# Storing the last set of a gate table in four parts, and reordering the loads between the up and the down products

## The chip, the cores and the metric

The kernel runs on one core of a Trainium2 chip. The metric is the device time in microseconds of one execution; lower is better.

## The reference, cut to what matters

The reference is one layer of a diffusion backbone over 384 tokens (128 context, 256 latent) of width 2048: a token mixer, then an expert mixer (`peer`). Only the expert mixer matters here. Each token picks 8 heads x 16 experts out of 16384 and gets a gate for each:

```python
def block(args):
    xb, ib, gb = args
    act = jax.nn.gelu(jnp.einsum('nd,nhkd->nhk', xb, eu[ib]))
    return jnp.einsum('nhk,nhkd->nd', act * gb, ev[ib])
```

`eu` and `ev` are the expert matrices of 16384 x 2048 float32 numbers each, `ib` the chosen indices and `gb` the gates.

## The kernel before, in words

The 256 latent tokens are computed densely: `expert_u` and `expert_v` are each read whole as 128 blocks of 128 x 2048 numbers (1 MB), the activation of every expert is computed for every latent token, and a dense gate table that is zero for experts not chosen selects. The 128 context tokens are computed by gathering the chosen rows, one row per token in each of 128 gathers (1 MB) for each matrix.

The stage before the change's place makes the gate table in four sets of 64 tokens (`GT`). TensorE builds it in PSUM, ScalarE copies it into `stage`, a buffer of two halves in `work`, and when a set is complete `store_set` (line 2012) stores the half into `gate_table` in HBM, [128, 128 keys, 64 tokens] float32. In HBM a key's 64 numbers of a set are 256 B in a row, so a set is 16384 pieces of 256 B, 4 MB. The half is next written two sets later. The fourth set lies in `stage[:, 1]`. The whole of `work` is used again afterwards: keys 64 to 127 of that half are where `v_raw[0]` and `v_raw[1]` lie (the landing buffers of `expert_v` blocks 0 and 1), keys 0 to 31 are `vg[2]` and keys 32 to 63 `vg[3]` (two of the four buffers of gathered `expert_v` rows).

Beside the table go the up products: 144 in all with the query ones (`M_DOWN`), of which the last 40 (`REST`, from product 104, `M_REST`) run in a stage of their own after the last set has been stored: 36 in a hardware loop (3 turns of 12) and 4 written out. For each of them SyncE loads a block of `expert_u` into one of three buffers (`load_fixed`, line 1873, and `rest`), ScalarE copies it to `whi` (line 2053; `keep_half`, line 1968, goes ahead of it and the gelu, line 2055, behind it), VectorE subtracts to get `wlo` (line 2466), TensorE multiplies (lines 1861 and 1862), and the activation of 128 experts for 256 tokens, 128 KB, is stored to `act_table` in HBM. VectorE also takes one gathered row block of `u_rows` per product (`dot`, line 2469), and GpSimd issues the next gather when it has (line 2286). SyncE issues the stores of activations in the loop (line 1910); the last five are issued by ScalarE (`spill_own`, line 2062), each right after its gelu.

Then the down products: 128 blocks of `expert_v` (`down`, lines 2247 to 2249), which SyncE loads into four buffers (line 1887), with the gates and activations of two blocks read back from the two tables by `groups` (lines 1914 and 1916), and 128 gathers of `expert_v` rows by GpSimd, which VectorE weighs (line 2505).

The order around the change is written out by hand, per engine. SyncE, behind its loop, loads the last up block (product 143), waits until all four sets have landed and until the first activations have (`L1923` in the rows is the wait on the sets, `L1933` the one on the last activation stores), reads the first group, loads `expert_v` blocks 0 and 1, reads the second group, then loads blocks 2 and 3 as buffers come free. GpSimd, behind the last gather of `u_rows`, waits for all four sets and starts to gather rows of `expert_v`. Each engine runs its list in order, so an instruction that waits, or whose issue is held, holds all behind it on that engine.

Of the kernel before, what the change touches and what calls it, by code (L numbers as in the profile page):

```python
# [38 lines left out]
PAIRS = DA // P  # L39
# [5 lines left out]
NK = 128  # L45
# [114 lines left out]
def build_program(nc, x_t, c_t, cols_in, tables_in, spread_in, w_ada, w_in, w2a2, w_s, b_s, state_t, w_out, w_query,  # L160
# [9 lines left out]
    with ctx:  # L170
# [1365 lines left out]
        with ExitStack() as n_scope, nc.Block() as block:  # L1536
            spread = stack_right(n_scope, "spread2", [16, PAIRS * P])
            inv = stack_right(n_scope, "inv2", [16, T])
            gn_mean, gn_dev = sem("gn_mean"), sem("gn_dev")
# [276 lines left out]
        fa_mask, fb_mask, fa_act = sem("fa_mask"), sem("fb_mask"), sem("fa_act")  # L1816
        table_done, staged = sem("table_done"), sem("staged")
        stage_out = [sem("stage_out0"), sem("stage_out1")]
        ug_landed, ug_used = [sem(f"ug_landed{r}") for r in range(UG)], sem("ug_used")
        vg_landed, vg_used = [sem(f"vg_landed{r}") for r in range(4)], sem("vg_used")  # L1820
        v_landed = [sem(f"v_landed{r}") for r in range(4)]
# [47 lines left out]
        with nc.Block() as block:  # L1869
            @block.sync  # L1870
            def _(sp):
                def load(r, src):
                    sp.dma_start(u_raw[r], src).then_inc(w_landed[r].sem, 16)

                def load_fixed(m):
                    if m >= M_SCAT + 3:
                        sp.wait_ge(w_low[(m - 3) % 2].sem, (m - 3) // 2 + 1)
                    elif 2 <= m < M_SCAT + 2:
                        sp.wait_ge(w_low[m % 2].sem, m // 2)
                    if m < M_PRE:  # L1880
                        kind, n = mix_of(m)
                        load(raw_at(m), (w_query if kind == "q" else expert_u)[n])
                    else:
                        load(raw_at(m), expert_u[m - NQ])

                def load_v(b, r):
                    sp.dma_start(v_raw[r], b.rearrange("i (k c) -> i k c", k=KD)).then_inc(v_landed[r].sem, 16)

                def spill(g):
                    sp.wait_ge(u_out.sem, g + 1)  # L1890
                    sp.dma_start(act_table[:, g, :], act_f[:, g % 2]).then_inc(spilled[g % 2].sem, 16)

                sp.dma_start(keys[:, :, :].rearrange("p (h s) k -> p h s k", s=2), keys_t).then_inc(keys_landed.sem, 16)
                sp.dma_start(x_kept, x[:, :, :]).then_inc(x_saved.sem, 16)
                for m in range(2, M_REST + 3):
                    load_fixed(m)
                    for done in ([m - 3] if m < M_SCAT + 2 else [m - 4] if m >= M_SCAT + 3 else []):
                        if M_PRE <= done:
                            spill(done - NQ)
                        elif 0 <= done and mix_of(done)[0] == "u":  # L1900
                            spill(mix_of(done)[1])

                def rest(it):
                    for n in range(TURN_OF):
                        sp.wait_ge(w_low[n % 2].sem, it * (TURN_OF // 2) + (M_REST // 2 + 1 + n // 2))
                        load(raw_at(M_REST + 3 + n),
                             expert_u[bass.ds(it * TURN_OF + (U_REST + 3 + n), 1)].rearrange("o p k c -> (o p) k c"))
                        sp.wait_ge(u_out.sem, it * TURN_OF + (U_REST - 1 + n + 1))
                        r_ = (U_REST - 1 + n) % 2
                        sp.dma_start(act_table[:, bass.ds(it * TURN_OF + (U_REST - 1 + n), 1), :].rearrange("p o t -> p (o t)"),  # L1910
                                     act_f[:, r_]).then_inc(spilled[r_].sem, 16)

                def groups(r, at):
                    sp.dma_start(gate_in[:, r].rearrange("p e t -> p (e t)"),
                                 gate_table[:, bass.ds(at, 2), :].rearrange("p e t -> p (e t)")).then_inc(gate_landed[r].sem, 16)
                    sp.dma_start(act_in[:, r].rearrange("p e t -> p (e t)"),
                                 act_table[:, bass.ds(at, 2), :].rearrange("p e t -> p (e t)")).then_inc(gate_landed[r].sem, 16)

                with sp.Fori(0, TURNS) as it:
                    rest(it)  # L1920
                load_fixed(M_DOWN - 1)
                for r in range(2):
                    sp.wait_ge(stage_out[r].sem, 16 * (SETS // 2))  # L1923
                    sp.wait_ge(spilled[r].sem, 16 * 2)
                groups(0, 0)
                load_v(expert_v[0], 0)
                load_v(expert_v[1], 1)
                groups(1, 2)
                for r in range(2):
                    sp.wait_ge(w_low[r].sem, M_DOWN // 2)  # L1930
                    load_v(expert_v[2 + r], 2 + r)
                for r in range(2):
                    sp.wait_ge(spilled[r].sem, 16 * (NK // 2))  # L1933

                def down(it):
                    for n in range(4):
                        if n % 2 == 0:
                            j = n // 2
                            sp.wait_ge(act_split.sem, it * 2 + (j + 1))
                            groups(j, it * 4 + (2 * j + 4))  # L1940
                        sp.wait_ge(w_low[n % 2].sem, it * 2 + (M_DOWN // 2 + 1 + n // 2))
                        load_v(expert_v[bass.ds(it * 4 + (4 + n), 1)].rearrange("o i d -> (o i) d"), n)

                with sp.Fori(0, NK // 4 - 1) as it:
                    down(it)
                sp.wait_ge(ug_used.sem, SLOTS)
                sp.wait_ge(x_saved.sem, 16)
                sp.dma_start(x[:, :, :], x_kept).then_inc(x_back.sem, 16)
                for k in range(0, KD, 4):
                    sp.wait_ge(added_back.sem, 4 + 2 * (k // 4 + 1))  # L1950
                    sp.dma_start(y_out[:, k:k + 4, :], x[:, k:k + 4, :]).then_inc(stores_y.sem, 16)
                sp.wait_ge(stores_y.sem, 16 * (KD // 4))

            @block.scalar
            def _(act):
# [55 lines left out]

                def store_set(s):
                    act.wait_ge(staged.sem, GT // 4 * (s + 1))
                    act.dma_start(gate_table[:, 0:NK, s * GT:(s + 1) * GT], stage[:, s % 2]).then_inc(stage_out[s % 2].sem, 16)

                for n in range(UPRE):
                    gelu(M_PRE + n, U_PRE + n)
# [39 lines left out]
                with act.Fori(0, TURNS) as it:  # L2057
                    for n in range(TURN_OF):
                        rest(it, n)
                def spill_own(g):  # L2060
                    act.wait_ge(u_out.sem, g + 1)
                    act.dma_start(act_table[:, g, :], act_f[:, g % 2]).then_inc(spilled[g % 2].sem, 16)

                spill_own(NK - 5)
                for n in range(REST - TURNS * TURN_OF):
                    rest(TURNS, n)
                    spill_own(NK - 4 + n)
                    if n == 2:
                        act.wait_ge(gated_.sem, 1)
                        nc.scalar.activation(act_hi[:, 0], by_tile(act_in[:, 0]), ACT.Copy).then_inc(act_high.sem, 1)  # L2070
# [212 lines left out]
            @block.gpsimd  # L2283
            def _(pool):
                def gather(rows, s, buf, landed):
                    nc.gpsimd.indirect_dma_start(out=buf, out_offset=None, in_=rows,  # L2286
                                                 in_offset=bass.IndirectOffsetOnAxis(ap=idx[:, s:s + 1], axis=0)
                                                 ).then_inc(landed.sem, 16)

                def gather_u(s):  # L2290
                    if s >= UG:
                        pool.wait_ge(ug_used.sem, s - UG + 1)
                    gather(u_rows, s, ug[s % UG], ug_landed[s % UG])

                for m in range(2, M_SCAT):
                    low_of(pool, nc.gpsimd, m)
                    h = (m - 1) // PER_HEAD - 1
                    if (m - 1) % PER_HEAD == 0 and 1 <= h < PKH:
                        pool.wait_ge(idx_ready.sem, 1)
                        pool.wait_ge(x_saved.sem, 16)  # L2300
                        for n in range(2):
                            gather_u(2 * (h - 1) + n)
                pool.wait_ge(idx_ready.sem, 2)
                for s in range(EARLY_DOTS, SLOTS):
                    gather_u(s)
                pool.wait_ge(stage_out[0].sem, 16 * (SETS // 2))
                pool.wait_ge(stage_out[1].sem, 16 * (SETS // 2))
                for s in range(SLOTS):
                    if s >= 4:
                        pool.wait_ge(vg_used.sem, s - 3)  # L2310
                    gather(v_rows, s, vg[s % 4], vg_landed[s % 4])
# [326 lines left out]
```

## Time and profile before

| what | us |
|---|---|
| runs: median, lowest, highest (3 runs) | 3013.83, 3012.21, 3022.41 |
| span of the profiled execution, first to last instruction | 3007.2 |
| median run less that span | 6.6 |
| TensorE busy, share of the span | 94% |
| VectorE, ScalarE, GpSimd busy | 72%, 41%, 28% |

The profiled execution's own time is given as its span; the time of a run also holds what lies before the first instruction and behind the last one. Times in the rows are microseconds from the first instruction, unless marked ns. PE is TensorE, PEld its weight loads, DVE VectorE, ACT ScalarE, POOL GpSimd and SP SyncE; a q behind the name is the engine's own queue, which issues DMAs. In rows of a timeline a start and a duration stand ahead, and in brackets what the engine idled before it and what ended that. In windows, the DMA share is the mean busy share of the 16 DMA engines; it can read slightly over 1 when they are full.

### The profile page before, as it was taken

How to read it: one execution, taken by the hardware profiler on the slowest of the kernel's cores; microseconds unless marked ns; L12 is line 12 of the kernel's file. 1: busy time of each engine (PE TensorE's matmuls, PEld its weight loads, DVE VectorE, ACT ScalarE, POOL GpSimd, SP SyncE). 2: the span in 40 equal slices, each digit the busy share in tenths (PEclk: the TensorE clock that was granted, in tenths of full speed). 3: DMA queues.
4: the chain of work that ended last, by engine and by line, in shares of the span. 5: the costliest groups of instructions: out<-in, count | busy, mean ns of one | idle time of the engine just before them, and what ended most of it. 6: DMA issues, size and time to landing. Idle time of an engine off the chain costs nothing.

```text
span 3007.2 us, 59572 instructions
## 1 busy us (share of the span) xinstructions
PE 2829.7 (94%) x24170; PEld 2487.6 (83%) x24170; DVE 2175.3 (72%) x3111; ACT 1224.4 (41%) x1857; POOL 838.0 (28%) x552
## 2 busy tenths in 40 slices
PE   6899999899999999889999999999998999999998
PEld 4799999577877869789988888888887887777876
DVE  2455532666566653559978999998888999899988
ACT  3333333333333333443336666654443333333333
POOL 0000000122222220047774444441122233433341
PEclk9999999799999989999999999999999999999999
DMA  9533333234334323246568999999999999999997
GB/s 404 227 126 127 125 126 112 88 132 146 118 135 162 142 101 126 82 162 214 209 225 333 363 403 395 393 403 406 417 386 411 418 418 417 418 418 417 418 418 308
DMA packets 207690, 815.60 MB, mean 271 GB/s; under 512 B 81520, under 2 KB 101104, under 8 KB 118416
## 3 DMA queue, kind: packets, MB, share of 16 engines
q1 hardware_dynamic: 104320, 527.05, 45.8%
q0 software_dynamic: 36864, 268.45, 21.5%
q10 hardware_dynamic: 66320, 17.43, 2.5%
q8 instruction: 139, 2.28, 0.3%
q14 instruction: 47, 0.39, 0.0%
HBM read 772.50 MB, written 40.37 MB: 270 GB/s over the span
## 4 chain that ended last, share of the span: by engine, by line
PE 28%; DMA 13%; DVE 8%; issue 4%; POOL 3%; ACT 1%; SPq 0%; DVEq 0%; ACTq 0%; POOLq 0%
DMA work<-act_table 10%; PE ps L1861 10%; PE ps L1862 5%; POOL wlo L1843 3%; PE ps L2247 2%; PE ps L2248 2%; PE ps L2249 2%; DVE work L2505 2%; DVE x L2396 2%; DVE wlo L1843 1%; PE ps L2142 1%; PE ps L2144 1%; PE ps L2143 1%; DVE wlo L2510 1%; DMA act_table<-act_f 1%
## 5 line engine op out<-in xcount | busy, mean ns | idle before, releaser
L1861 PE MATMUL ps<-hboth,whi 128*128 128x512 f32 x1664 | 588.4, 398 | 15.3 <-DVE wlo L1843 12.3
L1862 PE MATMUL ps<-hboth,wlo 128*128 128x256 f32 x1664 | 463.4, 278 | 0.0
L2247 PE MATMUL ps<-whi,hboth 128*128 128x512 f32 x1024 | 403.2, 394 | 27.5 <-DVE wlo L2510 22.4
L2248 PE MATMUL ps<-wlo,hboth 128*128 128x512 f32 x1024 | 400.8, 391 | 0.0
L2249 PE MATMUL ps<-whi,hboth 128*128 128x512 f32 x1024 | 400.5, 391 | 0.0
L2286 POOL DMA_INDIRECT work<-expert_v,idx x128 | 262.9, 2054 | 461.5 <-DVE work L2505 444.7
L1861 PEld LDWEIGHTS ps<-hboth,whi 128*128 128x128 f32 x1664 | 312.2, 188 | 88.3 <-DVE wlo L1843 14.4
L2286 POOL DMA_INDIRECT x<-u_rows,idx x128 | 236.4, 1847 | 434.8 <-DVE x L2396 248.6
L1862 PEld LDWEIGHTS ps<-hboth,wlo 128*128 128x128 f32 x1664 | 313.4, 188 | 0.0
L2505 DVE SCALAR_TENSOR_TENSOR work<-work,dots 128x2048 f32<-128x2048 f32 x127 | 297.7, 2344 | 0.1
L1843 POOL TENSOR_TENSOR wlo<-raw,whi 128x2048 fp32r<-128x2048 f32 x38 | 189.3, 4984 | 263.0 <-ACT whi L1848 262.9
L265 PE MATMUL ps<-hhi,whi 128*128 128x384 f32 x768 | 257.4, 335 | 2.7 <-DVE wlo L254 2.7
L266 PE MATMUL ps<-hlo,whi 128*128 128x384 f32 x768 | 257.1, 335 | 0.0
L267 PE MATMUL ps<-hhi,wlo 128*128 128x384 f32 x768 | 257.1, 335 | 0.0
L2247 PEld LDWEIGHTS ps<-whi,hboth 128*128 128x128 f32 x1024 | 193.7, 189 | 75.3 <-DVE wlo L2510 29.9
L2396 DVE SCALAR_TENSOR_TENSOR x<-x,htok 128x2048 f32<-128x2048 f32 x88 | 226.8, 2584 | 4.2 <-DMA x<-u_rows,idx 3.9
L254 DVE TENSOR_TENSOR wlo<-raw,whi 128x2048 fp32r<-128x2048 f32 x66 | 150.9, 2288 | 106.8 <-ACT whi L248 106.8
L2249 PEld LDWEIGHTS ps<-whi,hboth 128*128 128x128 f32 x1024 | 193.6, 189 | 40.6
L2248 PEld LDWEIGHTS ps<-wlo,hboth 128*128 128x128 f32 x1024 | 193.7, 189 | 39.7
L2086 ACT ACTIVATE whi<-raw 128x2048 fp32r<-128x2048 f32 x64 | 122.9, 1921 | 217.3 <-PE ps L2249 195.7
L2086 ACT ACTIVATE whi<-work 128x2048 fp32r<-128x2048 f32 x62 | 119.5, 1928 | 212.4 <-PE ps L2249 193.9
L1056 POOL MEMSET c<- 128x768 f32 x1 | 0.7, 738 | 571.6 <-POOLq L752 571.6
(373 smaller groups left out, 6172.5 us busy)
## 6 DMA issues: line engine op xcount, KB each, us to landing
raw<-expert_u SPq DMA_DIRECT2D x94, 1024.0 KB
x<-w_ada SPq DMA_DIRECT2D x64, 1024.0 KB, 5.4
work<-expert_v SPq DMA_DIRECT2D x64, 1024.0 KB
raw<-expert_v SPq DMA_DIRECT2D x64, 1024.0 KB
raw<-w_in SPq DMA_DIRECT2D x50, 1024.0 KB, 4.8
raw_more<-expert_u SPq DMA_DIRECT2D x34, 1024.0 KB
z<-w_ada SPq DMA_DIRECT2D x32, 1024.0 KB, 13.8
raw<-w_out SPq DMA_DIRECT2D x16, 1024.0 KB, 4.8
```

Of the source, the lines that this page charges most:

```text
L265: pe.matmul(bank, hi[:, k, :], hhi[:, k, :], start=(k == 0), stop=False)
L266: pe.matmul(bank, hi[:, k, :], hlo[:, k, :], start=False, stop=False)
L267: last = pe.matmul(bank, lo[:, k, :], hhi[:, k, :], start=False, stop=(k == KD - 1))
L1843: ops.tensor_tensor(wlo[:, r], u_raw[raw_at(m)], whi[:, r].bitcast(F32), ALU.subtract).then_inc(w_low[r].sem, 1)
L1861: pe.matmul(both, whi[:, r, k, :], hboth[:, :, k, CTX:T], start=(k == 0), stop=False)
L1862: last = pe.matmul(both[:, 0], wlo[:, r, k, :], hhi[:, k, CTX:T], start=False, stop=(k == KD - 1))
L2247: pe.matmul(bank, ah, vh[:, part], start=first, stop=False)
L2248: done = pe.matmul(bank, ah, vl[:, part], start=False, stop=False)
L2249: done = pe.matmul(bank, al, vh[:, part], start=False, stop=last)
L2286: nc.gpsimd.indirect_dma_start(out=buf, out_offset=None, in_=rows, in_offset=bass.IndirectOffsetOnAxis(ap=idx[:, s:s + 1], axis=0)).then_i ...
L2396: nc.vector.scalar_tensor_tensor(out=ug[s % UG], in0=ug[s % UG], scalar=1.0, in1=htok[:, :], op0=ALU.mult, op1=ALU.mult, accum_out=dots[:, ...
L2505: nc.vector.scalar_tensor_tensor(out=accs[:, :], in0=vg[n], scalar=dots[:, bass.ds(it * 4 + n, 1)], in1=accs[:, :], op0=ALU.mult, op1=ALU. ...
```

## The change

The fourth set is stored by four DMAs from ScalarE in place of one, each of 32 keys, in the order keys 64, 96, 0, 32, each with a semaphore of its own (reused ones, with their earlier counts as offsets). SyncE waits for the first two parts only, and loads `expert_v` blocks 0 and 1 right behind its loop; then come the store of activations 123, the waits on the first three sets and on the part of keys 0 to 31, the first group, and only then the last up block. The remaining four stores of activations are put between the loads that follow. ScalarE issues no store of activations any more. GpSimd waits for the part of keys 0 to 31 ahead of its third gather of `expert_v` rows, and for the part of keys 32 to 63 ahead of the fourth.

```diff
--- before.py
+++ after.py
@@ -1816,6 +1816,9 @@
         fa_mask, fb_mask, fa_act = sem("fa_mask"), sem("fb_mask"), sem("fa_act")
         table_done, staged = sem("table_done"), sem("staged")
         stage_out = [sem("stage_out0"), sem("stage_out1")]
+        LAST_PARTS = (64, 96, 0, 32)
+        part_out = {key: Tally(t.sem, v) for key, t, v in zip(
+            LAST_PARTS, (gn_mean, gn_dev, y_summed, y_high), (PAIRS, PAIRS, PAIRS, PAIRS + 1))}
         ug_landed, ug_used = [sem(f"ug_landed{r}") for r in range(UG)], sem("ug_used")
         vg_landed, vg_used = [sem(f"vg_landed{r}") for r in range(4)], sem("vg_used")
         v_landed = [sem(f"v_landed{r}") for r in range(4)]
@@ -1918,17 +1921,24 @@
 
                 with sp.Fori(0, TURNS) as it:
                     rest(it)
-                load_fixed(M_DOWN - 1)
                 for r in range(2):
-                    sp.wait_ge(stage_out[r].sem, 16 * (SETS // 2))
+                    sp.wait_ge(part_out[64 + 32 * r].sem, part_out[64 + 32 * r].v + 16)
+                    load_v(expert_v[r], r)
+                spill(NK - 5)
+                sp.wait_ge(stage_out[0].sem, 16 * (SETS // 2))
+                sp.wait_ge(stage_out[1].sem, 16 * (SETS // 2 - 1))
+                sp.wait_ge(part_out[0].sem, part_out[0].v + 16)
+                for r in range(2):
                     sp.wait_ge(spilled[r].sem, 16 * 2)
                 groups(0, 0)
-                load_v(expert_v[0], 0)
-                load_v(expert_v[1], 1)
+                load_fixed(M_DOWN - 1)
+                spill(NK - 4)
                 groups(1, 2)
                 for r in range(2):
                     sp.wait_ge(w_low[r].sem, M_DOWN // 2)
                     load_v(expert_v[2 + r], 2 + r)
+                    spill(NK - 3 + r)
+                spill(NK - 1)
                 for r in range(2):
                     sp.wait_ge(spilled[r].sem, 16 * (NK // 2))
 
@@ -2011,7 +2021,12 @@
 
                 def store_set(s):
                     act.wait_ge(staged.sem, GT // 4 * (s + 1))
-                    act.dma_start(gate_table[:, 0:NK, s * GT:(s + 1) * GT], stage[:, s % 2]).then_inc(stage_out[s % 2].sem, 16)
+                    if s < SETS - 1:
+                        act.dma_start(gate_table[:, 0:NK, s * GT:(s + 1) * GT], stage[:, s % 2]).then_inc(stage_out[s % 2].sem, 16)
+                        return
+                    for key in LAST_PARTS:
+                        act.dma_start(gate_table[:, key:key + 32, s * GT:(s + 1) * GT], stage[:, s % 2, key:key + 32]
+                                      ).then_inc(part_out[key].sem, 16)
 
                 for n in range(UPRE):
                     gelu(M_PRE + n, U_PRE + n)
@@ -2057,14 +2072,8 @@
                 with act.Fori(0, TURNS) as it:
                     for n in range(TURN_OF):
                         rest(it, n)
-                def spill_own(g):
-                    act.wait_ge(u_out.sem, g + 1)
-                    act.dma_start(act_table[:, g, :], act_f[:, g % 2]).then_inc(spilled[g % 2].sem, 16)
-
-                spill_own(NK - 5)
                 for n in range(REST - TURNS * TURN_OF):
                     rest(TURNS, n)
-                    spill_own(NK - 4 + n)
                     if n == 2:
                         act.wait_ge(gated_.sem, 1)
                         nc.scalar.activation(act_hi[:, 0], by_tile(act_in[:, 0]), ACT.Copy).then_inc(act_high.sem, 1)
@@ -2304,8 +2313,9 @@
                 for s in range(EARLY_DOTS, SLOTS):
                     gather_u(s)
                 pool.wait_ge(stage_out[0].sem, 16 * (SETS // 2))
-                pool.wait_ge(stage_out[1].sem, 16 * (SETS // 2))
                 for s in range(SLOTS):
+                    if s in (2, 3):
+                        pool.wait_ge(part_out[32 * (s - 2)].sem, part_out[32 * (s - 2)].v + 16)
                     if s >= 4:
                         pool.wait_ge(vg_used.sem, s - 3)
                     gather(v_rows, s, vg[s % 4], vg_landed[s % 4])
```

## Rows read from the trace of the kernel before

**Rows 1.** The page, part 2: DMA busy share in tenths and GB/s, in 40 slices.

```profile
DMA  9533333234334323246568999999999999999997
GB/s 404 227 126 127 125 126 112 88 132 146 118 135 162 142 101 126 82 162 214 209 225 333 363 403 395 393 403 406 417 386 411 418 418 417 418 418 417 418 418 308
```

**Rows 2.** Windows: us, busy PE, PEld, DVE, ACT, POOL, PEclk, DMA share, GB/s.

```profile
2160.00:2222.00 62.00, 62.00 (x360) 54.23 (x359) 54.23 (x45) 27.87 (x35) 10.31 (x11) 1.00 1.03 417
...
2300.00:2500.00 200.00, 198.27 (x873) 163.21 (x872) 185.70 (x108) 79.21 (x55) 70.57 (x36) 1.00 1.02 417
...
2700.00:2900.00 200.00, 195.07 (x857) 160.38 (x856) 183.24 (x107) 77.23 (x54) 77.46 (x36) 1.00 1.02 418
```

**Rows 3.** SyncE's queue in order of time, around the boundary of the two stages.

```profile
2224.24 0.35 SPq L1910 DMA_DIRECT2D act_table<-act_f  x1
2226.09 0.34 SPq L1873 DMA_DIRECT2D raw<-expert_u  x1
2241.59 0.33 SPq L1914 DMA_DIRECT2D work<-gate_table  x1
...
2242.44 0.91 SPq L1887 DMA_DIRECT2D work<-expert_v  x2
```

**Rows 4.** What SyncE's queue waited for: total us, times, longest.

```profile
SPq L1933 <- DMA act_table<-act_f: 21.6, 1, 21.6
...
SPq L1923 <- DMA gate_table<-work: 15.0, 1, 15.0
```

**Rows 5.** Windows again, across the boundary.

```profile
2236.00:2242.00 6.00, 2.95 (x18) 2.33 (x16) 3.65 (x3) 4.67 (x5) 0.00 (x0) 1.00 0.60 216
2242.00:2248.00 6.00, 6.00 (x37) 5.30 (x36) 6.00 (x5) 0.80 (x2) 3.84 (x3) 1.00 0.83 262
2248.00:2254.00 6.00, 4.56 (x27) 3.75 (x25) 2.64 (x5) 3.12 (x4) 2.76 (x3) 1.00 0.97 393
```

**Rows 6.** ScalarE in order of time, where it begins to issue stores.

```profile
2229.62 6.83 ACTq L2062 DMA_DIRECT2D act_table<-act_f  x1
2236.56 0.38 ACT L1968 ACTIVATE rstd<-ps 128x256 f32<-128x256 f32 x1 [6.97 <-issue]
...
2239.07 0.35 ACTq L2062 DMA_DIRECT2D act_table<-act_f  x1
```

**Rows 7.** TensorE at 2241 us.

```profile
2241.20 0.49 PE L1861 MATMUL ps<-hboth,whi 128*128 128x512 f32 x1 [3.05 <-DVE wlo L2466]
```

**Rows 8.** The four gate table stores, all: issue ns, then us to landing.

```profile
L2014 ACTq DMA_DIRECT2D gate_table<-work x4: 379/382/443, 1705.2 to 2028.4; - x4
...
DMA to landing us min/median/max: 96.9/110.7/213.0
```

**Rows 9.** The third of these stores by itself.

```profile
L2014 ACTq DMA_DIRECT2D gate_table<-work x1: 379/379/379, 1922.2 to 1922.2; - x1
...
DMA to landing us min/median/max: 118.1/118.1/118.1
```

**Rows 10.** The page, part 3: ScalarE's queue: packets, MB, share of 16 engines' span.

```profile
q10 hardware_dynamic: 66320, 17.43, 2.5%
```

**Rows 11.** Loads of expert_v to raw: issue ns, min/median/max.

```profile
L1887 SPq DMA_DIRECT2D raw<-expert_v x64: 332/333/1604, 2244.3 to 2959.5; - x64
```

**Rows 12.** ScalarE at the start of the remaining up products.

```profile
2028.40 0.38 ACTq L2014 DMA_DIRECT2D gate_table<-work  x1
...
2033.04 0.38 ACT L1968 ACTIVATE rstd<-ps 128x256 f32<-128x256 f32 x1 [3.13 <-PE ps L1862]
...
2038.51 0.39 ACT L1968 ACTIVATE rstd<-ps 128x256 f32<-128x256 f32 x1 [2.98 <-PE ps L1862]
```

**Rows 13.** VectorE at the same place.

```profile
2035.26 2.29 DVE L2466 TENSOR_TENSOR wlo<-raw,whi 128x2048 fp32r<-128x2048 f32 x1 [1.38 <-ACT whi L2053]
```

**Rows 14.** Windows after the hole that TensorE has at 2252.5 us.

```profile
2258.00:2260.00 2.00, 2.00 (x6) 1.52 (x6) 2.00 (x2) 0.27 (x1) 0.00 (x0) 0.50 1.04 426
2260.00:2262.00 2.00, 2.00 (x10) 1.60 (x9) 2.00 (x2) 0.00 (x0) 0.00 (x0) 0.90 1.03 431
```

## The prediction, made before the changed kernel was run

> **What bounds the kernel now.** I read the page first. DMA is busy for nine tenths or more in the last 17 of its 40 slices, at 383 to 418 GB/s until the last [rows 1]. The change lies inside that stretch, so busy TensorE alone does not tell the limit there. The windows split it in two. In the up stage (2160 to 2222 us) TensorE is busy for all 62 us at full clock and DMA is full too (share 1.03, 417 GB/s). In the down stage DMA stays at 417 to 418 GB/s over every long window while TensorE gets 873 matmuls done in one 200 us window and 857 in another: TensorE has holes, DMA has none [rows 2]. So the down stage goes at the pace of DMA, 1 MB block plus 1 MB gather plus 256 KB of gates and activations, 2.36 MB, or 5.66 us at 417 GB/s, per block.
>
> The up stage goes at the pace of TensorE: 5.5 us per product (ScalarE takes up successive products at 2033.04 and 2038.51 [rows 12], and 360 matmuls in 62 us are 0.172 us each, times the 32 of a product [rows 2]). What it must move per product is 1 MB of expert_u, 1 MB of gather and 128 KB of activations, 2.23 MB, or 5.34 us at 417 GB/s. The rest that makes DMA full there is the fourth gate table store. It runs in the gaps: issued at 2028.40 it takes 213.0 us to land, at 2241.4, where the third takes 118.1 and the fastest of the four 96.9 [rows 8, 9]. SyncE's queue shows who minds. After the last up load at 2226.09 it issues nothing until 2241.59 [rows 3]; the wait on the gate table accounts for 15.0 us, in one piece [rows 4]. In this time DMA runs dry.
>
> **What DMA idleness is worth.** In the three windows of 6 us from 2236 to 2254, the rates are 216, 262 and 393 GB/s [rows 5]. Against 417 this is 6 x (201 + 155 + 24) / 417 = 5.5 us of lost transfer. By the busy share (0.60, 0.83, 0.97 against 1.02) it is 6 x (0.42 + 0.19 + 0.05) / 1.02 = 3.9 us; the difference is small packets. What follows is DMA-bound, so this is the whole prize: **-5.5 us** taken, 3.9 the other end.
>
> **The change, part by part.**
>
> *Loads of expert_v 0 and 1 moved ahead.* They wait for parts 64 and 96 only, the first two in the queue, which are long landed at 2224, so SyncE issues them at about 2224.6 instead of 2242.44 [rows 3], and DMA has work through the gap. This earns the 5.5 us. Moved behind them is the last up load: 2226.09 before, after the store that waits for the gelu of product 139 (2229.6, where ScalarE's first store begins before [rows 6]) and two group reads, about 2231. It is needed 12 us after its old issue, by about 2238. Ahead of it in the queue are 2 blocks, two group reads and stores, with itself some 4 MB, while gathers take up to half the rate: between 4 MB / 417 = 10 us and 20 us, so it lands 2235 to 2245. TensorE may wait up to 7 us for it; I take 2. But it costs the total nothing while DMA is full, and it is full then: 0 counted, 0 to 3 for the range.
>
> *Five stores from ScalarE to SyncE.* The first held ScalarE for 6.83 us; the second, at 2239.07, took 0.35 [rows 6]. TensorE then waits 3.05 us [rows 7]. That hole closes. It lies ahead of the DMA-bound stage and inside the 5.5 us, so I count nothing for it. On SyncE five issues of 0.35 us lie beside DMA work. The last activation store, queued behind a 1 MB load, lands some us later than it might; SyncE waited 21.6 us for it before [rows 4] with gathers covering, and four gathers (4 MB, 10 us) cover it again: 0.
>
> *GpSimd's waits* on parts 0 and 32 come ahead of its third and fourth gathers, at over 2240; both landed by then, or within a few us while three gathers are queued: 0.
>
> *The four-part store.* The bytes and packets are the same. What is new is that ScalarE issues four DMAs in a row, and here the trace has a warning. A store of 16384 pieces is issued in 0.38 us and runs in the background [rows 8]. But the 6.83 us of the activation store fall exactly when the fourth gate store is still under way: its issue ends at 2236.45, the gate store lands at 2241.4, and once that is nearly through, the same instruction takes 0.35 [rows 6, 8]. The issue at 2028.40, 12 us before the third store landed (1922.2 + 118.1 = 2040.3), was not held [rows 9, 12]: by then little of it can have been left to queue. SyncE shows the same with small packets absent: the load issues take 0.333 us, the slowest, the eighth DMA in a row into an empty queue, 1.6 [rows 11]. I read this as: one DMA may be pending beyond what the queue holds; the next issue holds its engine until the one before is all queued. Then part 96 is issued when part 64 is nearly through, and so on, and **ScalarE stands still until three of the four parts are nearly through**.
>
> How long? ScalarE is not needed between 2028.8 and 2033.04 [rows 12]. It is wanted from then on. Without it no wlo is made and no partial sum taken, so TensorE ends product 105 at 2038.4 and stops; SyncE and GpSimd, whose next issues wait for VectorE, run dry, and the store gets DMA to itself. Its own time is then what counts: 2.5% of 3007.2 us, 75.2 us of all 16 engines for q10, which is nearly nothing but these four stores [rows 10]: 18.8 us for each, 4.7 us for a part. From 2040.3, when the store ahead has landed on all engines, three parts take 14.1 us, less about 1 us for what the queue holds: ScalarE goes on at 2053.4. From there to a ready wlo is 4.5 us (2033.04 to 2035.26 + 2.29 [rows 12, 13]), so TensorE restarts at 2057.9: a hole of 19.5 us. If parts overlap with the tail of the third store, it is 2 to 3 us shorter; I take 18.8. After a hole of 5 us the clock fell to 0.50 for some 2 to 3 us [rows 14]; call it 2 us lost after a longer one, 0 to 3.
>
> *How much of this reaches the end.* By TensorE, the up stage starts late by 18.8 + 2, and everything behind it: 20.8 - 5.5 = 15.3 us. By DMA, the store used to run in gaps that cost nothing; now its 18.8 us are paid with TensorE stopped, less the fourth part's share that still finds gaps (a few us; 0 to 4.7), and the gaps later stay empty: 18.8 - 2 + 2 - 5.5 = 13.3. In the new up stage only 5.34 of 5.5 us are used, which lets the loads near the boundary land sooner by a us or two. I take **+13**. With 3007.2 us as span that is 3020.2; with the 6.6 us between it and the median run, 3026.8, or 3013.83 + 13.
>
> **A rule against it.** *The row shows* an issue held for 6.83 us [rows 6]. The Trainium skill (DMA: Bandwidth & Descriptors, "Issuing engines are not separate DMA queues") says that spreading issues over engines saves only the sequencer's time to initiate, usually small beside the DMA. By that rule the three added issues would cost ScalarE some 1.1 us and the sum would be about -5, near 3009. The trace disagrees with "small" in the one place where a large scatter of small packets is pending.
>
> **The rivals.**
>
> *B, no hold; not slower.* The queue takes four pending DMAs. Place: ScalarE at 2028.8; price 3 x 0.38 us beside TensorE's slack. Then only the 5.5 us count: 3007.2 - 5.5 + 6.6 = 3008.3. For it: 0.38 us for 4 MB, an issue not held at 2028.40. Against it: 6.83 us behind a single store. It decides for this side if the second to fourth issues take under 1 us. Chance 0.16.
>
> *C, the hold is hidden.* It comes, but what DMA moves meanwhile is credited later, or the queue holds far more than I think: a hold of under 12 us in all, a net of -3 to +8, say 3016. For it: DMA is never idle in the hold, and the down stage is DMA-bound. Against it: TensorE, not DMA, sets the up stage, and 0.16 us of slack per product gives back 6 us over 36 products only if loads could run ahead, which three buffers don't allow. Chance 0.12.
>
> *D, a longer hold, or the late up load.* A part counts as queued only when landed on the slowest engine, or the last up load comes 7 us late and DMA runs dry behind it: 24 to 35 us more than before, 3040. Chance 0.08.
>
> *A, the forecast:* chance 0.64, with 3019 to 3036 as its own range: a hole of 14 to 24 us, clock 0 to 3, credit 3.9 to 5.5, late load 0 to 3.
>
> **The numbers.** 0.3% is 9 us, about what a measurement of this kernel can tell. A is slower in nine cases of ten (0.58) and else the same (0.06); D is slower (0.08); C is the same (0.10) or faster (0.02); B the same (0.11) or just faster (0.05). Together: slower 0.66, same 0.27, faster 0.07. The range 3009 to 3036 holds A, C and most of B.
>
> **What the new profile would show.** Right: the last gate table stores on ScalarE's queue with issues of 5 to 15 us each, 15 to 25 in all; a TensorE hole of 15 to 22 us beginning at 2038, with DMA share near 1 but GB/s near half; then a DMA share of about 0.95 in the up stage, parts landed by 2060, no issue gap of SyncE at 2226 to 2241, no hole at 2241. Wrong: ScalarE's four issues at 0.4 us each and the fourth part landing about 2241 (B); or the up stage later by 20 us, yet the last transfer no later than before (C); or a new DMA gap behind 2245 (D).

## The result, and the profile after

The changed kernel is slower. The ratio to the kernel before is 1.0075, with a 95% interval of 1.0050 to 1.0099; the medians in that comparison are 3029.72 us (11 runs, 3015.93 to 3038.69) and 3009.33 us (11 runs, 2993.06 to 3022.41). That is +15 to +30 us by the interval, +20.4 by the medians, where +13 was forecast and 3026.8 named.

ScalarE's timeline of the changed kernel, at the place of [rows 12]:

```profile
2040.82 0.38 ACTq L2028 DMA_DIRECT2D gate_table<-work  x1
...
2041.23 21.43 ACTq L2028 DMA_DIRECT2D gate_table<-work  x3
2062.92 0.38 ACT L1978 ACTIVATE rstd<-ps 128x256 f32<-128x256 f32 x1 [21.45 <-issue]
```

The first part is issued in 0.38 us, and the other three take 21.4 us together. But for one gelu at their start, ScalarE does nothing else meanwhile. "Issue" as the releaser says that it waited for no semaphore. All issues of the four parts, and their time to landing:

```profile
L2028 ACTq DMA_DIRECT2D gate_table<-work x4: 378/4454/12461, 2040.8 to 2057.9; - x4
...
DMA to landing us min/median/max: 10.8/13.2/18.4
```

The longest single issue, the second, takes 12.5 us, the last two 4.2 and 4.7. And the parts land after 10.8 to 18.4 us where the whole set took 213.0 [rows 8]: DMA was soon free for them, because nearly all else had stopped. TensorE's restart in the timeline, and four windows (columns as in [rows 2]) through the hole:

```profile
2067.56 0.79 PE L1864 MATMUL ps<-hboth,whi 128*128 128x512 f32 x1 [16.05 <-DVE wlo L2476]
```

```profile
2048.00:2052.00 4.00, 3.51 (x20) 2.77 (x19) 0.00 (x0) 0.00 (x0) 0.00 (x0) 1.00 1.08 336
2052.00:2056.00 4.00, 0.00 (x0) 0.00 (x0) 0.00 (x0) 0.00 (x0) 0.00 (x0) 0.87 1.00 224
2056.00:2060.00 4.00, 0.00 (x0) 0.00 (x0) 0.00 (x0) 0.00 (x0) 0.00 (x0) 0.50 1.02 220
...
2068.00:2072.00 4.00, 4.00 (x14) 3.32 (x14) 4.00 (x4) 0.42 (x1) 0.94 (x1) 0.50 1.03 318
```

From 2052 to 2060 every engine is at zero while the DMA engines are full with 256 B pieces at some 220 GB/s. After the hole TensorE runs 14 matmuls in 4 us at a granted clock of 0.50 (1.2 GHz), where the next window has 24 at 1.00 (2.4 GHz). Further on, in the middle of the up stage and in the down stage:

```profile
2144.00:2204.00 60.00, 60.00 (x342) 51.99 (x341) 50.97 (x44) 26.76 (x32) 10.31 (x11) 1.00 1.01 401
...
2700.00:2900.00 200.00, 194.27 (x850) 158.83 (x850) 181.81 (x108) 78.94 (x54) 75.59 (x36) 1.00 1.02 418
```

With the store gone DMA moves 401 GB/s in the up stage where it moved 417 [rows 2]; the down stage is as before. Last, SyncE's timeline at the boundary, the counterpart of [rows 3], and a window there (the row at 2288.45 is two issues with a wait between them):

```profile
2259.75 0.81 SPq L1890 DMA_DIRECT2D work<-expert_v  x2
...
2288.45 9.83 SPq L1894 DMA_DIRECT2D act_table<-act_f  x2
2300.36 0.35 SPq L1917 DMA_DIRECT2D work<-gate_table  x1
```

```profile
2296.00:2302.00 6.00, 4.50 (x20) 3.71 (x21) 4.98 (x5) 0.53 (x2) 0.00 (x0) 1.00 0.51 180
```

The expert_v blocks go out early and the old gap is filled. But from 2296 to 2302 DMA runs dry again, at 0.51 and 180 GB/s, up to where SyncE issues the next group read at 2300.36.

### The profile page after: what moved, and what is told of

Its sections match the earlier page's. It is cut to its first block, busy times and chain, and to the rows that moved or that the text cites. A ratio compares the mean times of both kernels' runs of the same rounds, so it can differ in the third digit from the quotient of the medians.

```text
span 3036.3 us, 59574 instructions
## 1 busy us (share of the span) xinstructions
PE 2836.6 (93%) x24170; PEld 2487.9 (82%) x24170; DVE 2173.2 (72%) x3111; ACT 1225.0 (40%) x1857; POOL 859.2 (28%) x552
## 3 DMA queue, kind: packets, MB, share of 16 engines
q0 software_dynamic: 36864, 268.45, 21.6%
## 4 chain that ended last, share of the span: by engine, by line
PE 24%; DMA 13%; DVE 10%; issue 5%; POOL 3%; ACT 1%; ACTq 1%; SPq 0%; another core or an unknown queue 0%; DVEq 0%; POOLq 0%
DMA work<-act_table 11%; PE ps L1864 9%; PE ps L1865 5%; POOL wlo L1846 3%; DVE work L2515 2%; DVE x L2406 2%; DVE wlo L1846 1%; PE ps L2151 1%; DVE wlo L2520 1%; PE ps L2152 1%; PE ps L2153 1%; PE ps L2216 1%; PE ps L2256 1%; PE ps L2258 1%; PE ps L2257 1%
## 5 line engine op out<-in xcount | busy, mean ns | idle before, releaser
L1864 PE MATMUL ps<-hboth,whi 128*128 128x512 f32 x1664 | 599.8, 404 | 41.5 <-DVE wlo L2476 22.0
L2295 POOL DMA_INDIRECT work<-expert_v,idx x128 | 284.7, 2224 | 439.8 <-DVE work L2515 412.7
```

Of the source, the lines that this page charges most:

```text
L1864: pe.matmul(both, whi[:, r, k, :], hboth[:, :, k, CTX:T], start=(k == 0), stop=False)
```

## How the runs are compared

Executions of one kernel differ by up to 29 us here, so small effects are read within one execution. Between 1700 and 2040 us, code that the change leaves alone, ScalarE waits in some executions for an earlier set's store: not at all in the first profile of the kernel before, 13.4 us in its second, 7.8 to 18.6 in seven of the other ten, not at all in three. The stretch from the first issue of the fourth set's store to the end leaves that out. The last three columns are the DMA rate in the first 200 us of the stretch (most of the up stage), the rate in the next 100 us (around the boundary), and the DMA time that these lose against 417 GB/s, 200 x (417 - first) / 417 + 100 x (417 - second) / 417. It counts idle DMA engines and also engines that are busy at a low rate:

| kernel | first issue | end | stretch | GB/s, 0 to 200 us | GB/s, 200 to 300 us | DMA time lost |
|---|---|---|---|---|---|---|
| before | 2028.4 | 3007.2 | 978.8 | 413 | 389 | 8.6 |
| before, second profile | 2040.0 | 3010.9 | 970.9 | 413 | 413 | 2.9 |
| changed | 2040.8 | 3036.3 | 995.5 | 371 | 395 | 27.3 |
| changed, second profile | 2038.4 | 3035.0 | 996.6 | 370 | 392 | 28.5 |
| four parts alone | 2020.8 | 3010.6 | 989.8 | 375 | 410 | 21.8 |
| stores on SyncE alone | 2038.4 | 3018.2 | 979.8 | 412 | 378 | 11.8 |
| two parts | 2039.8 | 3026.1 | 986.3 | 388 | 398 | 18.5 |
| small store behind the whole | 2041.1 | 3037.5 | 996.4 | 365 | 406 | 27.6 |
| parts spread | 2031.3 | 3006.6 | 975.3 | 412 | 400 | 6.5 |
| spread, last up load first | 2025.6 | 3000.9 | 975.3 | 412 | 398 | 7.0 |
| the same, next loads first | 2025.3 | 2996.7 | 971.4 | 412 | 414 | 3.1 |
| before, wait moved | 2040.2 | 3017.5 | 977.3 | 413 | 385 | 9.6 |

By the two profiles of each, the changed kernel's stretch is longer by 996.1 - 974.9 = 21.2 us, in line with the timed difference. Two profiles of the kernel before differ by 8 us, so differences under that in one pair of profiles are weak by themselves. The last column says where they come from: stretch less DMA time lost is 967.7 to 968.8 us in eleven of the twelve profiles and 970.2 in the first. Over the next 600 us DMA moves 417 or 418 GB/s in every one of them. So behind the first 300 us all kernels run alike, and a kernel gains or loses by the transfers that it misses before that.

The second profiles were taken with these expectations.

> The kernel before once more, for a second profile. What is asked is how far its stages differ between executions. If the wait of ScalarE on an earlier gate table store (15.6 to 18.6 us in three of the five other profiles, none in the kernel before) is chance, it may show here, and the stretch from the fourth gate table store's issue to the end, 978.8 us in the first profile, should be 972 to 981.

The earlier wait did show (13.4 us), and the stretch of 970.9 us lies one us under the range given. Here the fourth store lands after 208.8 us instead of 213.0, SyncE waits for it for 10.8 us instead of 15.0, and the gap of [rows 5] is nearly missing. The windows at its place:

```profile
2242.00:2248.00 6.00, 6.00 (x36) 5.30 (x35) 5.30 (x5) 2.49 (x3) 0.94 (x1) 1.00 0.99 372
2248.00:2254.00 6.00, 6.00 (x36) 5.26 (x36) 5.29 (x5) 2.49 (x3) 2.49 (x2) 1.00 0.99 388
```

This is 6 x (45 + 29) / 417 = 1.1 us lost, where the first profile lost 5.5.

> The changed kernel once more, for a second profile. The held issues should take 15 to 22 us again and the stretch from the fourth store's first issue to the end, 995.5 us in the first profile, should be 988 to 997; up products at 5.55 us instead of 5.65 would show the slower pace of the first profile to be chance.

The four issues took 21.4 us together (12.49 and 8.93 for two pairs), against 21.8 in the first profile, and the stretch was 996.6. The hope that the slow pace of the up products was chance was wrong: it is 5.65 us per product again.

## The experiments

Theory H: an issue on ScalarE's queue is held until the DMA before it is all queued. Rival R: the loss comes from the new order of the loads.

**Four parts alone.** The kernel before with the store split, all waits at their old places but for all four parts, all loads and activation stores as before:

```diff
-                    act.dma_start(gate_table[:, 0:NK, s * GT:(s + 1) * GT], stage[:, s % 2]).then_inc(stage_out[s % 2].sem, 16)
+                    if s < SETS - 1:
...
+                    for key in LAST_PARTS:
+                        act.dma_start(gate_table[:, key:key + 32, s * GT:(s + 1) * GT], stage[:, s % 2, key:key + 32]
+                                      ).then_inc(part_out[key].sem, 16)
```

> Theory H (ScalarE's issue of a DMA is held until the DMA before it on that queue is all queued): the second to fourth issues of the last gate table store hold ScalarE for some 21 us in all, as in the changed kernel, TensorE has a hole of some 16 us from product 106 on, and since the store lands 10 to 20 us after its issue SyncE's 15 us wait on it is gone as well. Time as the changed kernel: 13 to 24 us over the kernel before. Rival R (the loss comes from the new order at the boundary, the last up load behind two expert_v blocks): this order is the old one, so within 5 us of the kernel before, with or without held issues.

Ratio 1.0059 (1.0035 to 1.0084), stretch +14.9 over the mean of before. TensorE's restart in its timeline:

```profile
2047.40 0.79 PE L1864 MATMUL ps<-hboth,whi 128*128 128x512 f32 x1 [16.57 <-DVE wlo L2478]
```

The same hole as in the changed kernel, with the old order. The split alone makes most of the loss; R is out as the main cause. The table shows that its boundary is nearly free of gaps, 410 GB/s against 395 and 392 in the changed kernel: the parts land early, and the old order of loads and stores leaves little dry behind them.

**Stores on SyncE alone.** The kernel before with `spill_own` taken from ScalarE and five `spill` calls on SyncE; the last up load and the wait on all sets stay where they were:

```diff
                 load_fixed(M_DOWN - 1)
+                spill(NK - 5)
...
                 load_v(expert_v[1], 1)
+                spill(NK - 4)
                 groups(1, 2)
...
                     load_v(expert_v[2 + r], 2 + r)
+                    spill(NK - 3 + r)
+                spill(NK - 1)
```

> Both theories: ScalarE's 6.83 us issue at the boundary and TensorE's 3 us hole behind it are gone; SyncE still waits about 10 to 15 us for the gate table store, so DMA still runs dry there. 0 to -3 us against the kernel before, no verdict likely. A loss of over 8 us would mean that the moved stores themselves cost something.

A miss: 1.0020 (1.0001 to 1.0039), slower if anything. ScalarE's held issue is gone, but a new gap stands in the windows:

```profile
2248.00:2254.00 6.00, 6.00 (x37) 5.30 (x36) 5.29 (x5) 2.73 (x4) 1.71 (x2) 1.00 0.63 218
...
2278.00:2284.00 6.00, 6.00 (x25) 4.92 (x25) 5.12 (x5) 1.98 (x4) 0.00 (x0) 0.92 0.44 134
```

The first gap is the old one, behind the gate table wait. The second is new. SyncE stands at the last two activation stores until their gelus are done, and has issued nothing that DMA could do meanwhile; next group reads come at 2280.93 us. This is what the last experiments take up.

**Two parts.** The changed kernel with keys 64 to 127 and 0 to 63 as two DMAs:

```diff
-        LAST_PARTS = (64, 96, 0, 32)
+        LAST_PARTS = (64, 0)
...
-                        act.dma_start(gate_table[:, key:key + 32, s * GT:(s + 1) * GT], stage[:, s % 2, key:key + 32]
+                        act.dma_start(gate_table[:, key:key + 64, s * GT:(s + 1) * GT], stage[:, s % 2, key:key + 64]
```

> Theory H: only one issue is held, for the time that half the set takes to be queued: ScalarE is held some 9.4 us less than in the changed kernel (2 parts of 4.7 us each that nobody has to wait for), so 11 to 13 us in place of 21.4; time 11 to 15 us over the kernel before, some 9 us below the changed one. Rival R: time as the changed kernel.

From the timeline and its restart of TensorE:

```profile
2039.83 16.21 ACTq L2029 DMA_DIRECT2D gate_table<-work  x2
```

```profile
2060.93 0.79 PE L1865 MATMUL ps<-hboth,whi 128*128 128x512 f32 x1 [11.03 <-DVE wlo L2477]
```

15.8 us held (16.21 less 0.38) in place of 21.4, a hole of 11.0 in place of 16.05, and a stretch 9.8 us shorter than the changed kernel's. The direction and the stretch are as H says. The hold shrank by 5.6 us only, where 9.4 were expected. The expectation had counted wrongly: the changed kernel waits for three quarters of the set, as nobody waits for its last part, and this one waits for two, so one quarter of 4.7 us was to be saved and not two. The timed ratio, 1.0067 (1.0041 to 1.0094), can't be told from the changed kernel's.

**A small store behind the whole.** The kernel before, with 128 pieces of 512 B behind the undivided store (SyncE also waits for them ahead of its first group):

```diff
                     act.dma_start(gate_table[:, 0:NK, s * GT:(s + 1) * GT], stage[:, s % 2]).then_inc(stage_out[s % 2].sem, 16)
+                    if s == SETS - 1:
+                        act.dma_start(act_table[:, NK, 0:P], table("ident")).then_inc(gn_mean.sem, 16)
```

> The kernel before, with one small store (128 x 512 B, to padding that nobody reads) issued by ScalarE right behind the whole fourth store. Theory H (an issue is held until the DMA before it on the queue is all queued): this small issue is held for four parts' time where the changed kernel's three issues were held 21.4 us for three, so 24 to 28 us, and TensorE has a hole of some 20 us at product 106. Rival S (the parts themselves are slow to issue, by their shape): the small issue takes under 1 us and there is no hole.

ScalarE's timeline:

```profile
2041.11 0.38 ACTq L2015 DMA_DIRECT2D gate_table<-work  x1
2041.53 24.51 ACTq L2017 DMA_DIRECT2D act_table<-tab  x1
```

4 MB are issued in 0.38 us, and 64 KB behind them hold ScalarE for 24.5 us, with a hole of 19.7 us in TensorE. So what is paid is the DMA ahead, not the DMA that is issued or the shape of the parts. The hold ends at 2066.0, and the store ahead lands at 2067.6 (26.5 us after its issue). In the changed kernel the second part's issue ends 1.9 us before the first part lands, and in the kernel before the held issue ends 4.9 us before the gate store lands [rows 6, 8]. So the engine is let go before the DMA ahead has landed, which fits H: queued, not landed. The spread parts below say the same more plainly, as there DMA is shared with the loads and the two moments lie further apart. One run, 3039.29 us.

**Parts spread.** The changed kernel, with part 64 at its old place and the others 5, 11 and 10 products behind one another (the expectation names other distances; ScalarE's loop of three turns is written out for it):

```diff
+                PART_AT = {(0, 4): 96, (1, 3): 0, (2, 1): 32}
...
-                with act.Fori(0, TURNS) as it:
+                for turn in range(TURNS):
                     for n in range(TURN_OF):
-                        rest(it, n)
+                        rest(turn, n)
+                        if (turn, n) in PART_AT:
+                            store_part(PART_AT[turn, n])
...
```

> Theory H: the same four parts with 11 to 13 products between them find the queue empty or nearly so; every issue takes under 1 us, TensorE has no hole at the start of the up stage, and only the prize is left: 3 to 8 us under the kernel before. Rival R: the order at the boundary is that of the changed kernel, so the time is too, 15 to 25 us over.

Three issues take 0.38 us and the last 4.7: in this stage the parts take 33 to 84 us to land, and 10 products are 55 us. The third issue is not held though the part ahead lands only 15.7 us later, and the last is let go 11.8 us before the part ahead lands, so an issue does not wait for the landing. TensorE has no hole at the start of the up stage, and the stretch is 20.8 us shorter than in the changed kernel, so H holds. But it is at the level of before (975.3 against 974.9), and timed at 1.0024 (0.9999 to 1.0049): the prize of 3 to 8 us did not come. The windows say where it went:

```profile
2236.00:2242.00 6.00, 6.00 (x35) 5.21 (x35) 5.19 (x5) 2.49 (x3) 0.94 (x1) 1.00 1.01 417
...
2266.00:2272.00 6.00, 6.00 (x28) 4.95 (x28) 4.32 (x7) 3.15 (x5) 0.00 (x0) 1.00 0.53 186
2272.00:2278.00 6.00, 4.28 (x19) 3.21 (x18) 6.00 (x4) 3.53 (x3) 2.74 (x1) 1.00 0.95 348
```

DMA is full where it was dry, and dry 25 us later: 6 x (417 - 186 + 417 - 348) / 417 = 4.3 us.

**Spread, with the last up load first again.**

```diff
+                load_fixed(M_DOWN - 1)
                 for r in range(2):
                     sp.wait_ge(part_out[64 + 32 * r].sem, part_out[64 + 32 * r].v + 16)
                     load_v(expert_v[r], r)
...
                 groups(0, 0)
-                load_fixed(M_DOWN - 1)
```

> The spread parts, and the last up load issued ahead of expert_v blocks 0 and 1 again. Theory L (TensorE's late last up block costs something of its own): ScalarE's wait of 7 us for raw<-expert_u is gone, and the time from the first part's issue to the end falls by 2 to 6 us below the 975.3 us of the spread kernel. Theory D (from there on the time is DMA's, so the order of the loads does not matter): the wait is gone too, but the same stretch stays within 2 us of 975.3.

ScalarE's wait of 7.3 us for the last up block is gone and the stretch is again 975.3: theory D. Timed: 1.0022 (1.0000 to 1.0043). The order of loads is free while DMA is full. The later gap stayed, at 0.50 and 181 GB/s.

**Next loads first.** As the last one, and SyncE reads the next groups and loads blocks 4 to 7 as their buffers come free, with the last store between them and the wait for all stores behind:

```diff
+                sp.wait_ge(act_split.sem, 1)
+                groups(0, 4)
+                sp.wait_ge(w_low[0].sem, M_DOWN // 2 + 1)
+                load_v(expert_v[4], 0)
                 spill(NK - 1)
+                sp.wait_ge(w_low[1].sem, M_DOWN // 2 + 1)
+                load_v(expert_v[5], 1)
+                sp.wait_ge(act_split.sem, 2)
+                groups(1, 6)
+                for r in range(2):
+                    sp.wait_ge(w_low[r].sem, M_DOWN // 2 + 2)
+                    load_v(expert_v[6 + r], 2 + r)
                 for r in range(2):
                     sp.wait_ge(spilled[r].sem, 16 * (NK // 2))
...
-                with sp.Fori(0, NK // 4 - 1) as it:
+                with sp.Fori(1, NK // 4 - 1) as it:
```

> The spread kernel with the last up load first, and SyncE's next group reads and loads of expert_v 4 to 7 ahead of its wait for the last activation stores. Theory G (the DMA time that the early expert_v loads save is given back 20 us later, where SyncE stands waiting for the last two gelus and has issued nothing, DMA share 0.50 at 181 GB/s from 2260 to 2266 us): that dip is gone, and the stretch from the first part's issue to the end falls from 975.3 by 3 to 5 us, to 970 to 972. Rival P (the dip is due to GpSimd's 14 us wait for the last part, which keeps a gather from being queued): the dip stays or shrinks by less than half, and the stretch stays within 2 us of 975.3.

Windows:

```profile
2260.00:2266.00 6.00, 6.00 (x28) 4.96 (x27) 4.32 (x7) 3.56 (x5) 2.48 (x1) 1.00 1.04 425
2266.00:2272.00 6.00, 5.07 (x23) 3.88 (x22) 6.00 (x5) 3.01 (x3) 2.75 (x1) 1.00 0.91 341
```

The gap is down to 0.91 and 341 GB/s and the stretch fell by 3.9 us to 971.4, although GpSimd now waited 19.5 us for the last part, longer than the 14.1 before: G, not P. Timed: 0.9997 (0.9976 to 1.0017), so no gain over the kernel before can be shown.

**The wait moved in the kernel before.** The kernel before, with only the wait on the last activation stores behind the first turn of SyncE's down loop:

```diff
-                for r in range(2):
-                    sp.wait_ge(spilled[r].sem, 16 * (NK // 2))
...
-                with sp.Fori(0, NK // 4 - 1) as it:
+                down(0)
+                for r in range(2):
+                    sp.wait_ge(spilled[r].sem, 16 * (NK // 2))
+                with sp.Fori(1, NK // 4 - 1) as it:
                     down(it)
```

> The kernel before with only the wait on the last activation stores (20.7 to 21.6 us of SyncE's time) moved behind the next four loads. Theory G: DMA was already full behind 2250 us in the kernel before, so the wait cost nothing there: the stretch from the fourth store's issue to the end stays at 971 to 979 us and the time within 0.15% of the kernel before. If the wait cost DMA time there too, 3 to 6 us less.

Stretch 977.3, ratio 0.9986 (0.9966 to 1.0006): no difference that can be told. The test is weaker than it looks, as SyncE now waits 16.1 us at its group reads, where the buffer is not yet free, in place of most of the moved wait. What it shows is that moving the 21 us wait alone is worth nothing here. No kernel tried beats the kernel before by more than its interval.

## Why the prediction came out as it did

**The hold** was right, mechanism and place. Predicted: ScalarE still until three parts are nearly through, a TensorE hole of 18.8 us from product 105's end. Measured: 21.4 us of held issues, hole of 16.05 and, in the second profile, 16.26. The hold began 12 us later in the execution, but by the same product. The undivided store with a small one behind it shows that the pending DMA is what is waited for. That the size came so near is in part luck. The forecast let 11.5 us pass until the third store had landed. In the changed kernel that store had landed 65 us before the hold, and the first held issue took 12.5 us all the same; with four parts alone the third store landed 1.3 us after the hold began, and it was 12.4. What took the extra time of this issue were, as far as the windows tell, the loads still in flight: DMA moved 336 GB/s from 2048 to 2052, more than the 220 of the store by itself.

**The clock** was right: 14 matmuls in 4 us against 24 is 1.7 us lost in that window, 2 us were counted.

**DMA idleness turned into 5.5 us of gain** is the step that failed. In the 100 us at the boundary the kernel before loses 6.7 us of DMA time in one profile and 1.0 in the other; the changed kernel loses 5.3 and 6.0. So the credit of 5.5 us was in fact a charge of some 1.8, by the means. There are two reasons. The gap of [rows 5] was read rightly, but it was that of one execution, and in the second profile it is worth 1.1 us. And where the early expert_v loads fill it, another opens. That failure is in "four gathers cover it again: 0", for the activation stores moved to SyncE. In the kernel before ScalarE issued them, so SyncE had only to wait for their landing, and its own loads had gone out late enough to last until then. In the new order the loads and gathers are served earlier, SyncE's next ones still stand behind the last gelu, and DMA runs dry from 2296 to 2302 at 180 GB/s: (417 - 180) x 6 / 417 = 3.4 us in this window. The prize was given back 35 us later in the queue. In the changed kernel all parts have landed by 2069, so GpSimd's waits on them hold nothing up, and in the spread kernel the same dip goes when SyncE's next loads are issued first, so this is SyncE's order and not GpSimd's wait.

**The late last up load**: 6.83 us of ScalarE's time in the changed kernel (5.7 in the second profile), at the upper end of what was bounded, and 0 for the total was right, as the reversed order with the same stretch shows.

**A term that was not there**: the up products take 5.65 us in both profiles of the changed kernel against 5.55 in both of before, at the same granted clock of 1.00 (342 matmuls in 60 us; [rows 2] has 360 in 62). Over 36 products this is 3.8 us. What sets it is open. It also showed with the small store behind the whole (5.65), and not with four parts alone or two parts (5.55 both), so neither the hole nor the split makes it by itself. In the first two spread kernels it sets in at one point: products take 5.55 us up to the last part's issue, which is held for 4.7 us, and 5.65 behind it to the end of the stage. In the third, where that issue took 1.5 us, the pace stays at 5.55. In the first profile of the changed kernel the matmuls of product 105, ahead of the hole and behind a wait of 1.0 us, run at the slow pace already. So it is a state that a stage can fall into at a disturbance, and that then lasts; what decides it was not tried here.

**The sum**: the forecast had 18.8 us for the store, 2 off, 2 for the clock and 5.5 off for the prize, 13.3. By the table the first 200 us lose 22.3 us of DMA time in the changed kernel (mean of two) against 1.9 before, which is 20.4: 18.2 for the hole, as with four parts alone, and 2.2 for the slower pace. With 1.8 at the boundary this is 22.2, against 21.2 between the profiles. Counted by TensorE's time it is 16.1 + 1.7 + 3.8 = 21.6. The mechanism carried; most of the 8 us between is the prize that did not come, the rest the pace.

**The rule against it**: the Trainium skill (DMA: Bandwidth & Descriptors, "Issuing engines are not separate DMA queues") holds the time to initiate a DMA for usually small beside the DMA itself. The traces agree for an empty queue, 0.38 us, and disagree where a store of 4 MB in small pieces is still pending on the queue: 24.5 us for an issue of 64 KB.

## What to carry to other kernels

A DMA of many small pieces is cheap to issue (0.38 us here) and expensive to issue behind (24.5 us): the next DMA on that queue holds its engine until, as the holds show, the first is all queued. So such a store is best split only if the parts are issued well apart, or (not tried here) from an engine with nothing else to do. When a queue's gap is filled by loads moved ahead, look one buffer round further, at what must release the next loads; in a DMA-bound stage the saving counts only if that moves ahead too. Before a gap is priced, look at it in a second execution: this one was 5.5 us in one and 1.1 in the other. And where executions differ by more than the effect, measure from one landmark in the profile to the end, and count the DMA time lost in it.

## What the runs showed of the hardware beyond that

With the compute engines stopped, 256 B pieces from on-chip memory to HBM keep the DMA share at 1.00 to 1.02 at only 220 GB/s, against 417 with the large loads. TensorE stopped at 2051.5; the granted clock was 0.87 over the window from 2052 to 2056, then 0.50 to the end of the hole and in the window behind its restart, and 1.00 in the next. The undivided third store was also held in some executions, 12.5 us in the second profile of the changed kernel, where the store ahead took 124.8 us to land: the hold is a risk of the old code as well.
